# A hybrid trunk step with experts: another order of input parts, and the tokens' norm and rows on other engines

### What is the reference?

```
inv  = (mean(x*x, over D) + eps) ** -0.5           # one number per token
h    = x * inv * amp + shift                       # norm and modulation, per group of tokens
e    = h @ w_router                                # 16 logits; softmax, group of 4 by the sum of its best two,
                                                   # best two experts inside the best group
y   += share[e] * (silu(h @ w1[e]) * (h @ w3[e])) @ w2[e]      # 1024 -> 512 -> 1024, for the two chosen
```

### Which lines change?

The inverse norm of the tokens was a square root on ScalarE and a reciprocal on VectorE; it becomes a power of -0.5 on GpSimd, and the table of ScalarE's exponential is loaded earlier, before tile 6 is squared. Of the four blocks of token rows, VectorE made all (multiply by the norm and add the shift, from the bank); now it makes the first, and for the other three ScalarE multiplies and GpSimd adds. The first item takes its parts in the order w1 upper, w3 upper, w1 lower, w3 lower, the second item w3 upper, w1 upper, w1 lower, w3 lower; their weights are fetched in that order, and their tanh follows the third part, not the second. Each of the two sums behind the exponentials waits for its own exponential only.

```diff
@@ -49,6 +49,9 @@
 FIXED_ITEMS = 2
 ITEM_IN = [4 * len(e) for e in ITEM_EXPERTS]
 ITEM_OUT = [2 * len(e) for e in ITEM_EXPERTS]
+IN_PARTS = ((6, 1), (6, 0), (7, 1), (7, 0))
+IN_ORDER = [(0, 2, 1, 3), (2, 0, 1, 3)] + [(0, 1, 2, 3)] * (ITEMS - 2)
+TANH_PARTS = [max(order.index(0), order.index(1)) + 1 for order in IN_ORDER]
 ITEM_ROWS = [[slice(sum(WIDTHS[kind][:j]), sum(WIDTHS[kind][:j + 1])) for j in range(len(WIDTHS[kind]))]
              for kind in ITEM_KINDS]
 ITEM_TILES = [[(j, slice(at, at + min(WIDTHS[kind])))
@@ -434,8 +437,9 @@
         s_token_squares = sem("token_squares")
         s_route_vector = sem("turned_mean_logits")
         s_router_scaled = sem("router_scaled")
-        s_route_scalar = sem("root_exp")
+        s_route_scalar = sem("inverse_exp")
         s_tokens_ready = sem("tokens_ready")
+        s_rows_scaled = sem("rows_scaled")
         s_ident_in = sem("ident_in")
         s_mod_sum = sem("mod_sum")
         s_chunk_in = [sem(f"chunk_in{n}") for n in range(LANDINGS)]
@@ -596,6 +600,7 @@
         rows_sb = arg[0:16, :]
         token_var, token_root, token_inv = sm[:, 464:466], sm[:, 468:470], sm[:, 472:474]
         spare = sm[:, 476:477]
+        minus_half = sm[:, 496:498]
         rows_wide = sm[:, 480:496]
         rows_in = rows_wide.rearrange("p (g k) -> p g k", g=GROUPS)
         merged = uc[:, 4:12, :]
@@ -630,6 +635,10 @@
             return shd[:, SHD[name][0]:SHD[name][1]]
 
         ident = C("ident")
+
+        def row_part(n):
+
+            return n // 2, slice(512 * (n % 2), 512 * (n % 2) + 512)
 
         def heads(b, n=4):
             return bank[b][:, 0:n * 128].rearrange("p (a b) -> p a b", a=n)
@@ -694,7 +703,7 @@
                     sp.dma_start(slot_of(n)[:, cols], source[:, cols]).then_inc(s_weights_in[SLOT[n]], 16)
                 n += 1
 
-            fixed = [(e, part) for p in range(FIXED_ITEMS) for part in range(4) for e in ITEM_EXPERTS[p]]
+            fixed = [(e, part) for p in range(FIXED_ITEMS) for part in IN_ORDER[p] for e in ITEM_EXPERTS[p]]
             early = [0] * DEPTH
             for kind, layer, number in PLAN:
                 if kind == "moe":
@@ -737,9 +746,9 @@
                         for j, place_ in enumerate(ITEM_EXPERTS[p]):
                             found[p, j] = sp.value_load(ints[0:1, 2 + place_:3 + place_], min_val=0,
                                                         max_val=SORTED - 1)
-                    for part in range(4):
+                    for at, part in enumerate(IN_ORDER[p]):
                         for j in range(many):
-                            if p or many * part + j >= early[layer]:
+                            if p or many * at + j >= early[layer]:
                                 fetch(expert(p, j, part))
                     if p:
                         for part in (4, 5):
@@ -771,6 +780,8 @@
             pool.memset(condT[:, :, :], 0.0).then_inc(s_ones_set, 1)
             pool.memset(ones[:, :], 1.0).then_inc(s_ones_set, 1)
             pool.memset(ones_half[:, :], 1.0).then_inc(s_ones_set, 1)
+            pool.memset(minus_half, -0.5).then_inc(s_ones_set, 1)
+            pool.wait_ge(s_ones_set, 4)
             pool.dma_start(cst[:, 0:2 * P], consts[:, 0:2 * P]).then_inc(s_ident_in, 16)
             pool.dma_start(modp[:, :, :], mod_params).then_inc(s_mod_params_in, 16)
             pool.dma_start(par[:, 0:FILTER], params[0, :, 0:FILTER]).then_inc(s_mod_params_in, 16)
@@ -827,6 +838,15 @@
                 for g, wide in enumerate(wide_shift):
                     pool.dma_start(wide, row_scratch[layer, 8 * g:8 * g + 8, :].rearrange(
                         "k p -> (k p)").unsqueeze(0).broadcast_to([P, D])).then_inc(s_wide_in, 16)
+                pool.wait_ge(s_route_vector, 3 * layer + 2)
+                pool.tensor_tensor(token_inv, token_var, minus_half, ALU.pow).then_inc(s_route_scalar, 1)
+                pool.wait_ge(s_wide_in, 48 * (layer + 1))
+                pool.wait_ge(s_tokens_ready, 4 * layer + 1)
+                for i, n in enumerate(TURN_ORDER[1:]):
+                    g, cols = row_part(n)
+                    pool.wait_ge(s_rows_scaled, 3 * layer + i + 1)
+                    pool.tensor_tensor(htok[:, g, cols], htok[:, g, cols], wide_shift[g][:, cols],
+                                       ALU.add).then_inc(s_tokens_ready, 1)
 
 
         @block.tensor
@@ -1239,7 +1259,7 @@
                     take(4 + half)
                     for c in range(4):
                         if p == 0 and half == 0 and c == 2:
-                            moe_in(layer, 0, ((6, 1),))
+                            moe_in(layer, 0, (0,))
                         k = 4 * half + c
                         for g in range(GROUPS):
                             if p == 0 and c == 0:
@@ -1249,10 +1269,10 @@
                                              start=(g == 0), stop=(g == 1))
                     last.then_inc(s_gathered, 1)
 
-            def moe_in(layer, p, parts=((6, 1), (6, 0), (7, 1), (7, 0))):
+            def moe_in(layer, p, at=range(4)):
 
                 many = len(ITEM_EXPERTS[p])
-                for b, half in parts:
+                for b, half in (IN_PARTS[IN_ORDER[p][n]] for n in at):
                     if half:
                         take(b)
                         pe.wait_ge(s_hgat_hi, ITEMS * layer + p + 1)
@@ -1415,7 +1435,7 @@
                     if p:
                         moe_in(layer, p)
                     else:
-                        moe_in(layer, 0, ((6, 0), (7, 1), (7, 0)))
+                        moe_in(layer, 0, range(1, 4))
                     if p < PAIRS:
                         gather(layer, p + 1)
                     act_turn(layer, p)
@@ -1716,20 +1736,25 @@
                     if t > 1:
                         sc_e.wait_ge(s_squares_added, (KT - 1) * layer + t - 1)
                     if t == 6:
-                        sc_e.activation(spare, ones[:, 0:1], ACT.Sqrt)
+                        sc_e.activation(spare, ones[:, 0:1], ACT.Exp)
                     sc_e.activation(sq_tile[:, t % 2, :], x[:, t, :], ACT.Square).then_inc(
                         s_tile_squared, 1)
                     for g in range(GROUPS):
                         last = sc_e.activation(h[:, t, g_cols(g)], x[:, t, g_cols(g)], ACT.Copy,
                                                scale=amp_all[:, layer, 1, t, g:g + 1])
                     last.then_inc(s_tile_scaled, 1)
-                sc_e.wait_ge(s_route_vector, 3 * layer + 2)
-                sc_e.activation(token_root, token_var, ACT.Sqrt).then_inc(s_route_scalar, 1)
-                sc_e.activation(spare, ones[:, 0:1], ACT.Exp)
                 sc_e.wait_ge(s_route_vector, 3 * layer + 3)
                 for g in range(GROUPS):
                     sc_e.activation(rt[:, 0, g, :], rt[:, 0, g, :], ACT.Exp, bias=red[:, g:g + 1],
                                     accum_out=red[:, 2 + g:3 + g]).then_inc(s_route_scalar, 1)
+                for i, n in enumerate(TURN_ORDER[1:]):
+                    g, cols = row_part(n)
+                    sc_e.wait_ge(s_tokens_turned, 4 * layer + i + 2)
+                    sc_e.activation(htok[:, g, cols], bank[TURN_BANK[n]][:, :], ACT.Copy,
+                                    scale=token_inv[:, g:g + 1]).then_inc(s_rows_scaled, 1)
+                for i, n in enumerate(TURN_ORDER[1:]):
+                    sc_e.wait_ge(s_rows_scaled, 3 * layer + i + 1)
+                    sc_e.sem_inc(s_bank_free[TURN_BANK[n]], 1)
 
                 def gathered(p):
 
@@ -1762,7 +1787,7 @@
                 gathered(0)
                 for p in range(ITEMS):
                     n = ITEMS * layer + p
-                    sc_e.wait_ge(s_weights_used, ff_end(layer, p) - 2 * len(ITEM_EXPERTS[p]))
+                    sc_e.wait_ge(s_weights_used, ff_end(layer, p) - (4 - TANH_PARTS[p]) * len(ITEM_EXPERTS[p]))
                     sc_e.activation(th, bank[6][:, :], ACT.Tanh, scale=0.5).then_inc(s_ff_tanh, 1)
                     if p + 1 < ITEMS:
                         gathered(p + 1)
@@ -2263,22 +2288,16 @@
                 dve.sem_inc(s_bank_free[2], 1)
                 dve.sem_inc(s_route_vector, 1)
                 dve.wait_ge(s_route_scalar, 3 * layer + 1)
-                link(dve.reciprocal(token_inv, token_root))
 
                 def per_token(a):
                     return a.unsqueeze(2).broadcast_to([P, 2, N_EXPERTS])
 
                 def token_rows(n):
 
-                    g, cols = n // 2, slice(512 * (n % 2), 512 * (n % 2) + 512)
+                    g, cols = row_part(n)
                     dve.wait_ge(s_tokens_turned, 4 * layer + TURN_ORDER.index(n) + 1)
-                    stt(htok[:, g, cols], bank[TURN_BANK[n]][:, :], token_inv[:, g:g + 1],
-                        wide_shift[g][:, cols], ALU.mult, ALU.add).then_inc(s_tokens_ready, 1)
-
-                def rows_free(n):
-
-                    dve.wait_ge(s_tokens_ready, 4 * layer + TURN_ORDER.index(n) + 1)
```

(17 more changed lines are left out.)

### What did one profiled run look like?

How to read it: one execution, slowest core, us unless ns; L and a number is a source line. 1 busy time by engine, 2 the same in 40 slices (tenths; PEclk the granted TensorE clock), 3 DMA queues, 4 the chain that set the end, 5 groups by cost and what they waited for, 6 DMA issues and landing times.

```text
span 1112.4 us, 15622 instructions
## 1 busy us (share of the span) xinstructions
PE 1076.5 (97%) x5992; PEld 762.2 (69%) x5992; DVE 537.0 (48%) x1175; ACT 211.3 (19%) x448; POOL 41.4 (4%) x84
## 2 busy tenths in 40 slices
PE   6999999999999999999999999999999999999995
PEld 5678888888887445554358888888888854454443
DVE  2279987678755411221153786656643461111103
ACT  3251013232002100221033201132310310000001
POOL 0001110000000000000000111000000000000000
PEclk9999999999999999999999999999999999999999
DMA  9757975774599999999992487468456879999993
GB/s 378 310 209 266 315 266 202 275 303 172 205 416 405 388 404 422 421 422 419 419 417 112 157 326 277 182 252 320 187 235 250 329 322 421 420 422 421 419 420 128
DMA packets 58383, 351.25 MB, mean 316 GB/s; under 512 B 7248, under 2 KB 7424, under 8 KB 23232
## 3 DMA queue, kind: packets, MB, share of 16 engines
q1 hardware_dynamic: 54144, 337.75, 76.1%
q0 software_dynamic: 4160, 12.44, 3.0%
HBM read 345.95 MB, written 2.65 MB: 313 GB/s over the span
## 4 chain that ended last, share of the span: by engine, by line
PE 92%; DMA 3%; DVE 3%; ACT 2%; issue 1%; DVEq 0%; POOL 0%; SPq 0%; ACTq 0%; POOLq 0%
PE bank L948 27%; PE bank L1264 18%; PE bank L1291 9%; PE bank L1134 7%; PE bank L943 5%; PE bank L1155 5%; PE bank L1312 5%; PE bank L1247 5%; PE bank L959 2%; DMA cst<-in_consts 1%; DMA ring<-in_weights 1%; PE bank L932 1%; PE bank L1079 1%; PE bank L1017 1%; DVE par_rinv_condT L2094 1%
## 5 line engine op out<-in xcount | busy, mean ns | idle before, releaser
L948 PE MATMUL bank<-h,ring 128*128 128x256 f32 x992 | 219.1, 380 | 0.0
L948 PEld LDWEIGHTS bank<-h,ring 128*128 128x128 f32 x992 | 187.0, 190 | 27.4 <-issue 2.6
L1908 DVE SCALAR_TENSOR_TENSOR ring<-ring 128x1024 f32<-128x1024 f32 x160 | 189.6, 1222 | 16.6 <-DMA ring<-in_mod_weights 6.5
L1264 PE MATMUL bank<-ring,gates 128*32 128x512 f32 (+2 forms) x488 | 112.2, 593 | 2.0 <-ACTq L1772 2.0
L1264 PE MATMUL bank<-lent,gates 128*32 128x512 f32 (+2 forms) x432 | 106.7, 594 | 0.7 <-ACT gates L1747 0.7
L948 PE MATMUL bank<-h,spare_room 128*128 128x256 f32 x480 | 106.1, 380 | 0.0
L948 PEld LDWEIGHTS bank<-h,spare_room 128*128 128x128 f32 x480 | 90.5, 190 | 13.1 <-issue 1.1
L1264 PEld LDWEIGHTS bank<-ring,gates 128*32 128x32 f32 (+2 forms) x488 | 33.8, 122 | 53.0 <-issue 50.5
L2422 DVE COPY uc_zt_dsum<-bank 128x512 f32<-128x512 f32 x14 | 9.7, 692 | 105.9 <-PE bank L1291 105.9
L1264 PEld LDWEIGHTS bank<-lent,gates 128*32 128x32 f32 (+2 forms) x432 | 31.0, 122 | 39.8 <-issue 38.7
L1312 PEld LDWEIGHTS bank<-gates,uc_zt_dsum 128*128 128x128 f32 x224 | 41.4, 190 | 21.1 <-issue 16.1
(11 more groups left out here) (309 smaller groups left out, 1397.0 us busy)
## 6 DMA issues: line engine op xcount, KB each, us to landing
ring<-in_experts SPq DMA_DIRECT2D x74, 1024.0 KB, 17.3
ring<-in_weights SPq DMA_DIRECT2D x62, 1024.0 KB, 9.7
lent<-in_experts SPq DMA_DIRECT2D x59, 1024.0 KB, 14.1
ring<-in_mod_weights SPq DMA_DIRECT2D x80, 512.0 KB, 5.3
spare_room<-in_weights SPq DMA_DIRECT2D x22, 1024.0 KB, 8.4
spare_room<-in_experts SPq DMA_DIRECT2D x19, 1024.0 KB, 17.5
h<-in_experts SPq DMA_DIRECT2D x9, 1024.0 KB, 16.3
uc_zt_dsum<-in_experts SPq DMA_DIRECT2D x9, 1024.0 KB, 12.4
```

What stands on the lines that cost most here:

```text
L948: last = pe.matmul(bank[b][:, c * TOK:(c + 1) * TOK], w[:, k, c * P:(c + 1) * P], h[:, k, :], start=(k == 0), stop=(k == KT - 1))
L1264: last = pe.matmul(bank[b][rows, :], hgat[:, 4 * half + f, rows], w[j][:, f, :], start=(half == 1 and f == 0), stop=(half == 0 and f == 3) ...
L1908: last = dve.scalar_tensor_tensor(out, w, 0.5, cond_wide[:, c, :], ALU.mult, ALU.mult, accum_out=mod_all[:, of, row, c:c + 1])
```

### How fast was the old version?

| what | value |
|---|---|
| median of 3 runs | 1116.53 us (1115.17 to 1116.80) |
| profiled execution, its time and its span | 1114.29 us, 1112.4 us |
| TensorE (PE) busy | 1076.5 us, 97% |
| VectorE (DVE), ScalarE (ACT), GpSimd (POOL) busy | 48%, 19%, 4% |
| chain that ended last, by engine | PE 92%, DMA 3%, DVE 3%, ACT 2% |
| granted clock of TensorE, mean | 0.996 |
| DMA over the span | 313 GB/s read from HBM; 400 to 422 GB/s while experts run |

### What was expected?

TensorE was taken to set the time where the change acts; gains of 1.4 + 2.0 + 0.8 = 4.2 us, a little off for GpSimd, gave 1112.6 us, range 1110.2 to 1115.8 us.

### Faster or slower?

Slower: a run takes 0.63% more time than it did.

The change makes the kernel slower: 1122.87 us (median of 4 runs, 1122.24 to 1124.72) against 1115.85 us before in the same comparison, ratio 1.0063 (95% interval 1.005 to 1.0075), or 7.0 us. The profiled execution after has a span of 1121.0 us. Its opening, up to the router's first product, happened to be 1.7 us longer than in the profile before. That is not the change: in the profile of the old kernel with only the order of parts changed it was 1.5 us longer too, and in one of the changed kernel with its additions held back 0.4 us shorter. From the router's first product to the end the changed kernel takes 6.9 us longer.

The account below looks back on a forecast made before the run.

Parts of the forecast that it names:

- the third gain that it counted: At the router, in each layer: 0.25 us from the earlier table load plus 0.15 us behind the choice, 0.8 us in all.
- a little off for the power: At the router's norm: an unsized deduction from the 4.2 us gain, since GpSimd's power had no row in the profile.
- the strongest way to a slower kernel: GpSimd's power and additions delay choice or first gather over 2 us a layer, about 1118 us; slower had chance 0.09.
- 1.4 and 2.0 us of waits: TensorE's waits for ScalarE ahead of the first item's second part (1.4 us) and the second item (2.0 us) go.
- The weights' lead: At TensorE's last group: weights lead by some 4 us against about 2 us gained in this layer; no new wait.
- Norm and table load: At the router: the 1.28 us table load comes earlier; beside VectorE's 0.75 us block, only about 0.25 us a layer free.
- The block of token rows behind the choice: Ahead of the ranks: a 0.75 us VectorE block goes; fillers hide most, so some 0.15 us a layer is gained.

### Why was the prediction wrong?

A gain of about 4 us was forecast, with 1112.6 us as the likeliest time; the kernel took 1122.87 us, 7.0 us (0.63%) more than before.

**The main cause** is GpSimd's three additions of token rows beside VectorE's choice of experts. An addition of 512 columns takes 1.25 us, and each time VectorE came to a step with two inputs in the on-chip memory it stood until an addition ended: three steps took 3.45 us in place of 0.48 us in each layer, and TensorE waits for the choice. With the additions left out the three steps were back at their length and the kernel took 1113.71 us, 9.2 us less; with the same additions held until the choice was made, it took 1113.88 us. With GpSimd only filling rows with zeros at that place it took 1113.66 us and no step was longer. So it is not GpSimd's work as such; that it is the additions' reading, which the fill lacks, fits these runs, though reading alone was not run.

**What those 9 us are made of.** The lateness itself is 3.0 us a layer, 6.0 us in all (TensorE's wait for the choice is 4.6 us, 1.6 us without the additions). On top, TensorE had nothing to do for 4.6 us; its granted clock fell to between 0.5 and 0.75, and the fillers and the gather ran at it. With 28 fillers in place of 8, which kept TensorE at work through the wait and left VectorE as slow as it was, the clock stayed at 1.00, and from the ranks (the product that numbers each expert's tokens) to the first item's first product passed 4.1 us in each layer, not 5.74 and 6.07: the clock's share is 3.6 us. By the totals it is 3.0 us: that kernel took 1119.17 us, 4.0 us more than the one before, run beside it. The two together are 9.6 us. Without the additions weights were waited for 0.6 us longer, so 9.0 us should come back; 9.2 us did by the totals, 8.7 us by the traces. A difference of two totals is good to about 1 us.

**The step of the prediction that failed** is the third gain that it counted, 0.4 us a layer at the router. Its sum had no term for ScalarE's copies and GpSimd's additions, without a reason, took only a little off for the power, and otherwise counted what VectorE is spared. It did name that the additions may slow VectorE's small steps, as the strongest way to a slower kernel, near 1118 us; but it gave a slower kernel 9 chances in 100, and the clock no part in it. What the runs showed in its place: the choice came 3.3 us later in each layer, 3.0 of it by the additions, and the clock took 3.6 us more in both layers together. An addition on an idle engine is free only if it takes nothing from the engine that has the critical steps.

**Smaller terms.**
- The order of parts: 1.4 and 2.0 us of waits were to go, and both went (3.7 us by the starts of the products). Alone, with norm and rows as before, the order brought 1.9 us (1113.91 us), not 3.4.
- The weights' lead is why. The prediction read it at the last product of the last item, some 4 us. The tight places were the output product of the item before and the next one. In the second layer before, their pieces landed only 1.1 and 0.8 us ahead of them, and the order gains 1.8 us a layer; with the order alone, waits for weights at these two grew from 0.3 to 1.7 us in all. The trace before had the sign: an idle of 0.26 us at the first of these places in the first layer, put down to "issue", the profile's word for idle with no releaser seen.
- Norm and table load: 0.25 us a layer was to come free, if the power on GpSimd was as fast as root and reciprocal. It took 0.71 us for two columns, and from the step ahead of it to the first that uses it passed 1.15 us where it was 0.78: 0.4 us lost. The earlier table load brought hardly anything: from that first step to the end of the choice passed 4.56 us without the additions, 4.61 us before, since the steps of the choice now waited for VectorE's own block of token rows (0.24 us). So without the additions TensorE waited 1.6 us for the choice, 1.28 us before.
- The block of token rows behind the choice was to bring 0.15 us a layer; without it, from the ranks to the gather passed 1.33 us in place of 1.71, so 0.4 us.

**The sum by the traces**, the changed kernel against the one before: the choice is later by 2 x 3.3 us; from the ranks to the first product, 1.15 and 1.48 us more, which is the clock less what the spared block gives; the order takes 3.7 us off; weights add 1.3 us. That is 6.6 + 2.6 - 3.7 + 1.3 = 6.8 us; the traces differ by 6.9 us from the router on, the totals by 7.0 us.

Open: whether the order would bring its full 3.4 us with weights fetched sooner was not tried, nor whether an instruction of GpSimd that only reads stops VectorE.

### What carries over to other kernels?

Before work is moved to an idle engine, ask which instructions on the critical path it will run beside, and what they share: here the idle engine's work cost some 9 us where it was and about 1 us when it began 2.6 us later in each layer. A stall of this kind shows as longer busy time of the victim, so compare the durations of the same steps, not the waits. And where TensorE is the bound, a new wait can be paid again through its clock: here waits of 4.6 us in each layer were, 3.6 us in all, while with waits of 1.6 us the groups behind ran at full clock. A wait that goes is a gain only as far as the weights' lead reaches, which is to be read at every product near the end and not at the last alone.

### What did the hardware show beside that?

- VectorE's reductions were not held up by GpSimd's additions (0.20 us before and after), nor was the step whose one input comes from a bank (0.19 us beside the additions when these were held back); of the steps that ran beside additions, only those with two inputs in the on-chip memory were (0.96 to 1.28 us for 0.2, and 1.04 us for 0.42).
- VectorE got in between two additions, and each of its steps then stood behind the next one: three additions stopped three steps, 2.49 us for two and 0.96 us for the third.
- A power of 128 x 2 elements on GpSimd took 0.71 us, an addition of 128 x 512 took 1.25 us; ScalarE's root and VectorE's reciprocal of the same two columns took 0.20 and 0.17 us.
